# Eleven weight panels of the S5 stage: from float32 products to products of split weights

## The diff under test

Eleven panels that were plain become split: the second, fourth and sixth of f, i and og, the second of cx and the second of cx2. GpSimd makes all four quarters of their rests. ScalarE makes their high parts in `read_outputs`, one panel ahead of the output that it reads there. The high parts of the normalized input (`x_high`), one quarter per group before, are all made in group 0. A plain panel's products wait for its quarters one by one, not for all four first. The stream refills the slot of a split panel as its rests are made.

```diff
--- before.py
+++ after.py
@@ -76,18 +76,23 @@
 NPANELS = _n
 
 
+SPLIT = ("v2", "o", "if", "ga", "gb1", "ga2", "gb", "gc1", "merge", "wout", "up", "down", "in2", "wout2", "pq", "eu", "ev", "pg")
+
+
+MIXED = tuple(PANELS[name] + k for name in ("f", "i", "og") for k in (1, 3, 5)) + (PANELS["cx"] + 1, PANELS["cx2"] + 1)
+
+
 def _runs():
 
     names, runs = list(PANELS) + [None], []
     for a, b in zip(names, names[1:]):
-        first, end, split = PANELS[a], NPANELS if b is None else PANELS[b], a in SPLIT
-        if runs and runs[-1][2] == split:
-            runs[-1] = (runs[-1][0], end, split)
-        else:
-            runs.append((first, end, split))
+        for n in range(PANELS[a], NPANELS if b is None else PANELS[b]):
+            split = a in SPLIT or n in MIXED
+            if runs and runs[-1][2] == split:
+                runs[-1] = (runs[-1][0], n + 1, split)
+            else:
+                runs.append((n, n + 1, split))
     return runs
-
-
 
 
 ML_FIRST, ML_HEADS, ML_PER_HEAD, ML_ALL = 2, 7, 4, 19 + GATES_1 + HEAD_GB
@@ -98,7 +103,6 @@
 
 
 
-SPLIT = ("v2", "o", "if", "ga", "gb1", "ga2", "gb", "gc1", "merge", "wout", "up", "down", "in2", "wout2", "pq", "eu", "ev", "pg")
 RUNS = _runs()
 
 
@@ -625,12 +629,13 @@
 
             def project(n, p, src, i=None, pern=0, perp=0, norm=None):
 
-                arrive(n, i, pern)
                 if i is not None:
                     pe.wait_ge(evac_done, i * perp + (p - 3))
                 elif p >= 4:
                     pe.wait_ge(evac_done, p - 3)
                 for k in range(KD):
+                    if k % 4 == 0:
+                        wait_landed(pe, n, k // 4, i, pern)
                     if norm is not None and k % 4 == 0:
 
                         pe.wait_ge(rms_out, RO[norm] + k // 4 + 1)
@@ -696,6 +701,14 @@
                             project_split(n + j, p + j, None, i)
                 for j in range(done + 4 * turns, count):
                     project_split(n + j, p + j, None)
+
+            def project_mixed(n, p, count, first=False):
+
+                for j in range(count):
+                    if is_split(n + j):
+                        project_split(n + j, p + j, "hn" if first and j == 1 else None)
+                    else:
+                        project(n + j, p + j, hn1)
 
             def project_loop(n, p, count, src, first=None):
 
@@ -832,9 +845,9 @@
                 if g == 0:
                     project_loop(PANELS["q"], ZQ + 1, 5, hn1)
                 else:
-                    project_loop(PANELS["f"] + 6 * (g - 1), ZF + 6 * (g - 1), 6, hn1)
+                    project_mixed(PANELS["f"] + 6 * (g - 1), ZF + 6 * (g - 1), 6, g == 1)
                 s5_outputs(g)
-            project_loop(ml_panel(0), ZC, ML_FIRST, hn1)
+            project_mixed(ml_panel(0), ZC, ML_FIRST)
             n = PANELS["glu"]
             arrive(n)
             pe.wait_ge(S["s5_gelu"], 4)
@@ -889,12 +902,12 @@
                 pe.matmul(ps[:, 5, P:T], hvt[:, 0:P], hms[:, T:T + P], start=False, stop=True,
                           skip_group_check=True).then_inc(S["hg_o"], 1)
 
-            project_loop(ml_panel(ML_FIRST), ZC + ML_FIRST, ML_HEADS - ML_FIRST, hn1)
+            project_mixed(ml_panel(ML_FIRST), ZC + ML_FIRST, ML_HEADS - ML_FIRST)
             hg_values(0)
             for h in range(HG):
                 j = ML_HEADS + ML_PER_HEAD * h
                 hg_scores(h)
-                project_split(ml_panel(j), ZC + j, None if h else "hn")
+                project_split(ml_panel(j), ZC + j, None)
                 hg_across(h)
                 project_split(ml_panel(j + 1), ZC + j + 1, None)
                 hg_output(h)
@@ -2171,7 +2184,7 @@
                             evac.link(fn(dst[:, bass.ds(i * (4 * T) + (at + j) * T, T)], ps[:, (p + j) % 4, 0:T], ACT.Copy))
                         evac.leave(turns)
                 for j in range(4 * turns, count):
-                    if is_split(n) and j < count - 1:
+                    if is_split(n + j + 1) and j < count - 1:
                         high_parts(act, n + j + 1)
                     act.wait_ge(panel_done, n + j + 1)
                     evac.link(fn(dst[:, (at + j) * T:(at + j + 1) * T], ps[:, (p + j) % 4, 0:T], ACT.Copy))
@@ -2216,11 +2229,13 @@
                 step.link(fn(s5tmp, s5re, ACT.Sin, scale=0.5))
                 tell("s5_sin", fn(s5sin, s5re, ACT.Sin))
                 if g == 0:
-                    read_outputs(PANELS["q"], ZQ + 1, 5, z, ZQ + 1)
+                    for q in range(4):
+                        act.wait_ge(rms_out, RO[0] + q + 1)
+                        x_high(act, "hn", q, hn1)
+                        read_outputs(PANELS["q"] + q, ZQ + 1 + q, 1, z, ZQ + 1 + q)
+                    read_outputs(PANELS["q"] + 4, ZQ + 5, 1, z, ZQ + 5)
                 else:
                     read_outputs(PANELS["f"] + 6 * (g - 1), ZF + 6 * (g - 1), 6, z, ZF + 6 * (g - 1))
-                act.wait_ge(rms_out, RO[0] + g + 1)
-                x_high(act, "hn", g, hn1)
                 act.wait_ge(S["s5_pre"], g + 1)
                 tell("s5_gelu", fn(yt(g), s5tmp[:, 0:T], ACT.Gelu_apprx_tanh))
             read_outputs(ml_panel(0), ZC, ML_FIRST, z, ZC)
@@ -2605,6 +2620,9 @@
                 fold(pool, 0, sq_first, q)
             for q in range(4):
                 x_rest(pool, "hn", hn1, q)
+            for n in MIXED:
+                rests_all(pool, n)
+            pool.wait_ge(w_lo_dve, 2 * len(MIXED))
             for h in range(HG):
                 n = ml_panel(ML_HEADS + ML_PER_HEAD * h)
                 for k in range(ML_PER_HEAD):
```

## What the kernel has to compute

```python
h = rms_norm(x, mix_norm[l])
(u_a, q_b, f_b, i_b, og_b, cx_c, v_c, o_c, ig_c, fg_c, gates) = jnp.split(h @ w_in[l], splits, axis=-1)
y_a = s5_mixer(u_a, s5_lam_re[l], s5_lam_im[l], s5_log_dt[l], ...)      # 4 groups of states here
y_b = hgrn2_mixer(q_b, f_b, i_b, og_b, lbs[l], hg_norm[l])              # silu(q), sigmoid(f), log, cumsum
y_c = mlstm_mixer(cx_c, v_c, o_c, ig_c, fg_c, ml_conv_w[l], ...)
merged = sigmoid(g_a) * (y_a @ wb[:r_a]) + sigmoid(g_b) * (y_b @ wb[r_a:r_b]) + sigmoid(g_c) * (y_c @ wb[r_b:])
x = x + merged @ w_out[l]
```

## Where the time went without the edit

| | |
|---|---|
| time, median of 3 | 3715.73 us (3710.56 to 3715.81) |
| the profiled execution's own time; its span | 3713.92 us; 3712.3 us |
| PE busy | 3606.3 us (97%) |
| DVE, ACT, POOL busy | 57%, 48%, 51% |
| granted TensorE clock, mean | 0.988 |
| DMA over the span | 181 GB/s |

### Its profile

How to read it: one execution, slowest core, us unless ns; L and a number is a source line. 1 busy time by engine, 2 the same in 40 slices (tenths; PEclk the granted TensorE clock), 3 DMA queues, 4 the chain that set the end, 5 groups by cost and what they waited for, 6 DMA issues and landing times. The chain is left out here.

```text
span 3712.3 us, 69414 instructions
## 1 busy us (share of the span) xinstructions
PE 3606.3 (97%) x21548; PEld 3184.2 (86%) x21548; DVE 2122.0 (57%) x3453; ACT 1776.4 (48%) x3031; POOL 1878.4 (51%) x1337
## 2 busy tenths in 40 slices
PE   8999999999999999998998998999999999999999
PEld 6889989999888888888868998888888888888889
DVE  6659755555777775336544478655555433333355
ACT  1134455544444444555334455445545555555554
POOL 0006665455455554444135467777776455555533
PEclk9999999999999999999999999999999999999999
DMA  5444544565677755664334554777777777777754
GB/s 174 145 144 153 155 148 138 175 201 169 196 229 233 236 187 183 194 193 126 125 102 150 168 183 153 174 186 187 183 188 196 232 215 219 218 215 216 217 179 158
DMA packets 388739, 672.34 MB, mean 181 GB/s; under 512 B 75968, under 2 KB 76096, under 8 KB 386064
## 3 DMA queue, kind: packets, MB, share of 16 engines
q1 hardware_dynamic: 344304, 630.48, 55.1%
q0 software_dynamic: 44320, 40.32, 5.2%
HBM read 649.53 MB, written 21.10 MB: 181 GB/s over the span
## 5 line engine op out<-in xcount | busy, mean ns | idle before, releaser
L461 ACT ACTIVATE whi<-ring 128x512 fp32r<-128x512 f32 x2180 | 1360.1, 632 | 1323.1 <-PE ps L650 471.8
L474 POOL TENSOR_TENSOR wlo<-ring,whi 128x512 fp32r<-128x512 f32 x718 | 965.7, 1346 | 1054.8 <-ACT whi L461 1054.2
L474 DVE TENSOR_TENSOR wlo<-ring,whi 128x512 fp32r<-128x512 f32 x710 | 574.1, 815 | 859.7 <-ACT whi L461 840.1
L680 PE MATMUL ps<-xhl,whi 128*128 128x512 f32 x2944 | 1045.5, 400 | 10.2 <-POOL wlo L474 10.2
L681 PE MATMUL ps<-xhl,wlo 128*128 128x256 f32 x2944 | 827.8, 281 | 0.0
L648 PE MATMUL ps<-xhl,whi 128*128 128x256 f32 x2256 | 651.6, 289 | 40.3 <-POOL wlo L491 12.5
L680 PEld LDWEIGHTS ps<-xhl,whi 128*128 128x128 f32 x2944 | 554.7, 188 | 151.3 <-issue 10.8
L649 PE MATMUL ps<-xhl,whi 128*128 128x256 f32 x2256 | 643.9, 285 | 0.0
L650 PE MATMUL ps<-xhl,wlo 128*128 128x256 f32 x2256 | 643.7, 285 | 0.0
L681 PEld LDWEIGHTS ps<-xhl,wlo 128*128 128x128 f32 x2944 | 558.2, 190 | 0.0
L761 PE MATMUL ps<-whi,xhl 128*128 128x512 f32 x1360 | 529.1, 389 | 0.0
(11 more groups left out here) (254 smaller groups left out, 4067.5 us busy)
## 6 DMA issues: line engine op xcount, KB each, us to landing
ring<-stream SPq DMA_DIRECT2D x2380, 256.0 KB
gates<-arena POOLq DMA_DIRECT2D x16, 1024.0 KB, 7.1
arena<-gates POOLq DMA_DIRECT2D x32, 512.0 KB, 6.5
gates<-arena POOLq DMA_INDIRECT x256
res<-xT SPq DMA_DIRECT2D x4, 512.0 KB, 7.6
res<-xT POOLq DMA_DIRECT2D x1, 2048.0 KB, 10.9
outT<-res POOLq DMA_DIRECT2D x1, 2048.0 KB, 7.6
parked<-outT POOLq DMA_DIRECT2D x1, 2048.0 KB, 10.5
```

What stands on the lines that cost most here:

```text
L461: act.activation(quarters(whi, g), quarters(ring[:, n % SLOTS, :], g), ACT.Copy).then_inc(w_hi, 1)
L474: eng.tensor_tensor(quarters(wlo, g), quarters(ring[:, n % SLOTS, :], g), quarters(whi, g).bitcast(F32), ALU.subtract).then_inc(done, 1)
L680: pe.matmul(ps[:, p % 4, :], whi[:, b], xhl[:, :, t], start=(k == 0), stop=False, skip_group_check=True)
```

## On the chip

Run time went up by 0.51%.

| | before | after |
|---|---|---|
| median | 3715.73 us (3710.56 to 3718.11, 5 runs) | 3730.52 us (3725.69 to 3736.35, 5 runs) |
| ratio | | 1.0051, 95% interval 1.0039 to 1.0064 |
| the profiled execution's span | 3712.3 us | 3724.1 us |
| granted TensorE clock, mean | 0.988 | 0.986 |

The change made the kernel slower, by 14.8 us or 0.4% as the medians stand and by 0.5% as the ratio on record has it. The span of the one profiled execution grew by 11.8 us. The rests of the newly split panels are made by a helper of their own, L486.

What follows compares the result with a forecast made beforehand. The prediction took TensorE to bound the S5 stage. Its terms, 10.8 - 1.15 + 4.9, summed to +14.5 us, put at +16 for a lower clock: 3732 us, between 3716 and 3745.

Steps and rivals of the forecast that it cites:

- 3 us that come back: Behind cx2: of the 7.9 us lost there, an estimated 3 come back, since VectorE then lags less in the heads.
- 1.5 us for the clock: Whole kernel: idle stretches may lower the clock for a while, so the sum of +14.5 was put at +16.
- 12.7 us that eleven split panels could gain: S5 stage: eleven split panels would save 11 x 1.15 = 12.7 us if their parts were always ready.
- The three groups: +10.8 forecast: Groups: 5.9 us lost on panel f+1 against 2.3 won later, +3.6 per group, +10.8 for three.
- start the group's second panel at 114.4 us: Panel f+1: sines end at 112.31, first high quarter takes 0.63 us, GpSimd's rest 1.35, so TensorE starts about 114.4.
- forecast for 120.2: Panel f+1: TensorE follows GpSimd, three more quarters at 1.4 to 1.5 us, ending near 120.2; before, 114.3.
- 2.3 was forecast: Fourth and sixth panels of a group: parts made in time behind a plain panel, 2.3 us won per group.
- The second panel of cx: -1.15 forecast: Second cx panel: it finds its parts ready and saves 1.15 us.
- The second panel of cx2: +7.9 forecast: Second cx2 panel: high parts follow the logarithm, ending at 267.3; panel ends near 275.3, before 267.4: +7.9 us.
- 14.5 was forecast without the clock: Sum of the terms for all places: 10.8 - 1.15 + 4.9 = +14.5 us.
- The rival, that ScalarE makes the parts early enough and 12.7 us are won: Sines don't hold the parts back; 12.7 us won, time 3703 us; chance given for faster overall 0.12.

## Afterwards

### Why the prediction was right

The direction and the mechanism came out: products that wait for parts which stand behind other work in ScalarE's order. 3732 us was forecast and 3730.52 measured. That they agree to 1.5 us is partly luck. Some terms of the sum were off and offset one another, two of them (3 us that come back, 1.5 us for the clock) had no row behind them, and the loss itself is known only roughly: 11.8 us by the profiled spans, 14.8 by the medians, some 19 by the ratio.

**The main cause.** The change split the one panel of each of three groups whose high parts stand behind two sines in ScalarE's program, and one panel of cx2 whose high parts stand behind a chain of activations that ends in a logarithm. TensorE stood still 5.2 us in each group and 8.8 us before the cx2 panel, 24.4 us in all, more than the 12.7 us that eleven split panels could gain. With those high parts moved ahead of the sines the ratio to the kernel before fell from 1.0051 to 1.0012; with the cx2 panel alone plain again it was 1.0032; with both, 0.9998 (0.9989 to 1.0008).

**The three groups: +10.8 forecast, +9.6 measured.** The forecast had TensorE start the group's second panel at 114.4 us, which counted on the sines ending at 112.3. It started at 112.8: the sines ended 2.1 us sooner, at 110.2, and GpSimd's first quarter took 1.7 us where 1.35 was forecast. The sines came sooner because the change had also taken GpSimd's subtraction of the input away from beside VectorE's angle computation, whose first four operations took 1.5 us in place of 3.7. With that reordering alone the sines ended 2.1 us sooner and the time stayed (ratio 0.9997). The forecast had the moved `x_high` in the diff and put no term on it. The panel's end, forecast for 120.2, was at 120.0: what the earlier start gave, half clock took. After 5.2 us of idle time the granted clock was 0.50 for 3 us, and the panel took 7.2 us where 5.9 is usual. The views by stretch of the kernel after, from 112.8 to 115.8 and from 116.1 to 119.9 us (PE, PEld, DVE, ACT and POOL busy, PEclk, DMA, GB/s):

```profile
112.80:115.80 3.00, 3.00 (x14) 3.00 (x15) 2.90 (x4) 0.00 (x0) 3.00 (x3) 0.50 0.35 124
116.10:119.90 3.80, 3.80 (x34) 3.80 (x34) 3.73 (x3) 0.00 (x0) 0.74 (x1) 1.00 0.56 178
```

PE is 100% busy in both rows and issues 14 products in 3.0 us in one, 34 in 3.8 in the other: half clock (1.2 GHz of 2.4). The Trainium skill, "TensorE: Matmul & The Clock Gate", Part 1, says that the engine's clock is gated to 1.2 GHz when it has stood idle; the trace agrees, with 0.50 after the waits of 5.2 and 8.8 us. The fourth and sixth panels found their parts ready, as forecast, and gained 2.5 us a group where 2.3 was forecast.

**The second panel of cx: -1.15 forecast, about +0.4 measured,** up to the end of the GLU. Its parts were ready, but the GLU behind it then waited 1.3 us for its weights. The forecast stopped at the panel and didn't ask whether the next panel's load keeps up with a shorter one.

**The second panel of cx2: +7.9 forecast, +9.6 measured** between the GLU and the first scores. The wait was 8.8 us, as forecast (from the end of cx2's first panel to 2.0 us behind the logarithm); the panel then took 7.5 us in place of the forecast 6.0, at half clock for the first part. The general allowance of 1.5 us for the clock stood for all four places; the trace shows about 1.3 us in each group and 1.6 here, 5.5 in all.

**What comes back: 3 forecast, 3.5 measured**, between the scores at 309 us and 494 us. 2.2 us of it are what the forecast meant, a wait for VectorE that is gone; the other 1.2 us are luck of one execution. The kernel before waits 2.2 us for VectorE's rest at 303 us, and behind it its clock fell; the kernel after with the cx2 panel alone plain again has the same wait and kept its clock. The first two lines are of the kernel before, the last two of that one (of the stretches: PE busy, PEclk, DMA, GB/s):

```profile
305.55 0.38 PE L648 MATMUL ps<-xhl,whi 128*128 128x256 f32 x1 [2.19 <-DVE wlo L498]
307.00:309.00 2.00, 2.00 (x11) 0.50 0.78 198
```

```profile
315.37 0.38 PE L653 MATMUL ps<-xhl,whi 128*128 128x256 f32 x1 [2.15 <-DVE wlo L502]
317.00:319.00 2.00, 2.00 (x20) 1.00 0.87 243
```

From the first scores to the products at 478 to 494 us the two kernels with the cx2 panel split take 185.4 us each and have no such wait. The five with it plain have a wait of 2.0 to 2.2 us there: three of them take 187.6 to 187.7 us at full clock, and the other two, of which the kernel before is one, 188.8 and 189.0.

By the trace the sum is 9.6 + 0.4 + 9.6 - 3.5 = 16.1 us at 494 us, where 14.5 was forecast without the clock and 16 with it. The rival, that ScalarE makes the parts early enough and 12.7 us are won, would not have come true even with the parts early: with them ahead of the sines and the cx2 panel plain, ten split panels won nothing that can be told from noise. In that kernel two of the three groups wait 1.9 us for VectorE's state, whose operations GpSimd's rests slow down, some split panels wait for GpSimd's quarters, and the nine split panels of the groups, which could save 9 x 1.15 = 10.4 us, save 1.8 from the outputs of group 0 to those of group 3 (132.5 us, before 134.3). So the 12.7 us, worked out from TensorE's rows alone, were not to be had in this stage with GpSimd making all the rests; no kernel was run in which VectorE makes a part of them.

What stays open: why the lag shrinks from 16.4 to 13.3 us between 1,980 and 3,600 us, where the change touches nothing. The traces of other kernels move by as much against the kernel before in stretches that their edits don't touch: with the cx2 panel alone plain again the lag went from 7.2 us at 624 us to 3.8 at 1,905. So it may be no more than the scatter of single executions.

### What to carry to other kernels

When a change gives an engine new work in the middle of its program, look for what stands ahead of that work in the same engine's order, and take the end of that as the earliest time for whoever needs the result: all four waits here could be read off two kinds of ScalarE rows in the trace before, the sines and the logarithm. An idle time can cost more than its length: behind 5.2 and 8.8 us of it the next products ran at half clock, and 1.3 and 1.6 us more were lost. And cheaper work on the bounding engine is worth only what the makers of its inputs allow beside what they already do: with VectorE at operations that read twice from SBUF, GpSimd's rest of a panel took 8 us, longer than the 5.9 us in which TensorE uses it up. Before saying what comes back, look for a wait downstream that the delay will hide: here it was one of 2.2 us.

### What the runs showed of the hardware

GpSimd and VectorE slow each other down, and by how much depends on the operands. In the traces of all these kernels GpSimd's four quarters of a panel took 4.96 us with VectorE idle (1.27 each), 5.9 to 7.0 beside a mix, and 8.0 to 9.0 where VectorE ran operations with two inputs in SBUF for all or most of the time. VectorE in the kernel after, while GpSimd made the rests of f+1 (110.9 to 116.8):

```profile
113.24 2.48 DVE L1295 TENSOR_TENSOR arena<-ps,arena 128x1024 f32<-128x1024 f32 x2
115.76 2.16 DVE L1295 TENSOR_TENSOR arena<-arena 128x1024 f32<-128x1024 f32 x1
```

and the same two in the kernel before, with GpSimd idle:

```profile
114.38 2.48 DVE L1282 TENSOR_TENSOR arena<-ps,arena 128x1024 f32<-128x1024 f32 x2
116.89 1.22 DVE L1282 TENSOR_TENSOR arena<-arena 128x1024 f32<-128x1024 f32 x1
```

Those with one input from PSUM (`ps`) kept their 2.48 us; the one with both inputs in `arena` went from 1.22 to 2.16. VectorE's scan (eight operations of 128x256, both inputs in `arena`) went from 5.77 us with GpSimd idle to 9.40 beside it. The Trainium skill, "SBUF — State Buffer", section "Who interferes with whom", says that a VectorE instruction with two SBUF inputs contends with a GpSimd one that reads SBUF, and that one with at most one such input doesn't, outside the two-port modes. These rows agree. The four TENSOR_SCALAR operations at the group's start took 3.66 us beside GpSimd and 1.52 without, and one of 128x1024 with one SBUF input 1.64 us beside it (at 111.56 in the kernel after) and 0.69 without; whether they are of the two-port modes no run here tells.
